# K projection in plain f32 from shared weight units, with the side matmuls of a hybrid attention block moved, on eight cores

## What was changed

- K is computed by one plain f32 matmul per product in place of three f32r ones (`keys`). Its weights come in eight 1 MB units that hold both column blocks for two k tiles (`w_k`, `keys_blocked`); the first is loaded in halves. K0's last two k tiles are run ahead of K1's, and `s_k0` tells ScalarE that K0 is done.
- x turned comes four k tiles at a time (the first four in three pieces), and ScalarE only weights it into a second buffer. The high and low parts of K's weights and of x are gone.
- The tables and `line` are issued by ScalarE's queue and no more by SyncE's.
- The queries' turn, the scores, the combining, `gated_turn` and `b_turn` stand later, and ahead of an even k tile in all cases.
- B0 and B1 use banks 4 and 5 and wait for all eight exponentials; X0 waits for H1 to have left, and no more for B1.

```diff
-FIRST_PART = " ".join(f"K{b}.{m}" for m in range(KT // 2) for b in range(2)) + """
+FIRST_PART = " ".join(f"K0.{m}" for m in range(KT // 2)) + """
...
-BANK = {"Q0": 0, "Q1": 1, "C0": 2, "H0": 0, "C1": 2, "H1": 0, "B0": 2, "B1": 3, "V0": 4, "V1": 5}
+BANK = {"Q0": 0, "Q1": 1, "C0": 2, "H0": 0, "C1": 2, "H1": 0, "B0": 4, "B1": 5, "V0": 4, "V1": 5}
-BANK_BEFORE = {"H0": "Q1", "C1": "C0", "H1": "H0", "B0": "C1", "B1": "C1", "X0": "B1"}
+BANK_BEFORE = {"H0": "Q1", "C1": "C0", "H1": "H0", "X0": "H1", "V0": "B0", "V1": "B1"}
...
+STREAM = (0, 1, 2, 3, 6)
+RAW_PLACES += [("ring", 6, 0, K_END), ("rot", 0, 0, LAST["K0"]), ("rot", 1, 0, K_END)]
+XT = 2
...
+for _w in "T0 K0 K1 T1 F K2 F F K3 T2 S0 F K4 S1 F K5 T3 S2 F K6 S3 F K7".split():
+    if _w == "F":
+        LOADS.append(("U", _later.pop(0)))
...
-Q_TURN_AT = ("C0", 3, 2)
+Q_TURN_AT = ("H0", 1, 0)
-SCORE_AT = {("H0", 0, 1): 0, ("H0", 1, 1): 1, ("H0", 2, 1): 2, ("H0", 3, 1): 3,
-            ("C1", 0, 1): 4, ("C1", 1, 1): 5, ("C1", 2, 1): 6, ("C1", 3, 1): 7}
-COMBINE_AT = {("H0", 1, 2): 0, ("H0", 2, 2): 1, ("H0", 3, 2): 2, ("C1", 0, 2): 3,
-              ("C1", 1, 2): 4, ("C1", 2, 2): 5, ("C1", 3, 2): 6, ("H1", 0, 2): 7}
-GATED_TURN_AT = {("C1", 2, 0): 0, ("B0", 2, 0): 1}
-B_TURN_AT = {("B1", 1, 0): 0, ("X0", 0, 1): 1}
+SCORE_AT = {("H0", 2, 0): 0, ("H0", 3, 0): 1, ("C1", 0, 0): 2, ("C1", 1, 0): 3,
+            ("C1", 2, 0): 4, ("C1", 3, 0): 5, ("H1", 0, 0): 6, ("H1", 1, 0): 7}
+COMBINE_AT = {("H0", 3, 2): 0, ("C1", 0, 2): 1, ("C1", 1, 2): 2, ("C1", 2, 2): 3,
+              ("C1", 3, 2): 4, ("H1", 0, 2): 5, ("H1", 1, 2): 6, ("H1", 2, 2): 7}
+GATED_TURN_AT = {("C1", 2, 2): 0, ("B1", 0, 0): 1}
+B_TURN_AT = {("B1", 2, 0): 0, ("X0", 0, 2): 1}
...
             def load_turned(m):
-                if XT_FREE[m] > 0:
-                    sp.wait_ge(s_used, XT_FREE[m])
+                if m >= XT:
+                    sp.wait_ge(s_xt_weighted, UK * (m - XT + 1))
+                    sp.wait_ge(s_own, OWN_MADE[UK * (m - XT) + UK - 1])
...
+            def turned_weighted(k):
+                wait_turned(act, k)
+                n = k // UK
+                if XT_FREE[n] > 0:
+                    act.wait_ge(s_used, XT_FREE[n])
+                act.activation(xt[n % XT][:, k % UK, :], xt_raw[n % XT][:, k % UK, :], ACT.Copy,
+                               scale=norm_col(k)).then_inc(s_xt_weighted, 1)
...
             def keys_out(b):
-                act.wait_ge(s_used, LAST[f"K{b}"] + 1)
                 if b == 0:
+                    act.wait_ge(s_k0, 1)
                     act.wait_ge(s_rstd, 2 * ST)
+                else:
+                    act.wait_ge(s_used, K_END)
...
-            for m in range(KT // 2):
-                turned_hi(m)
-                hi(UNIT_OF["K0", m])
-                hi(UNIT_OF["K1", m])
...
+            for u in range(K_END):
+                for kk in range(2):
+                    turned_weighted(2 * u + kk)
...
+                if 3 <= u < 3 + ST:
+                    x_square(u - 3)
...
-            for m in range(KT // 2):
-                turned_lo(m)
-                lo(UNIT_OF["K0", m])
-                lo(UNIT_OF["K1", m])
...
+            def keys(u, b, kk):
+                k = 2 * u + kk
+                for t in range(ST):
+                    ins = pe.matmul(bank[:, 4 * b + t, :], xt[k // UK % XT][:, k % UK, t * P:(t + 1) * P],
+                                    k_rows(w_raw, u, kk)[:, b, :], start=k == 0, stop=k == KT - 1)
+                return ins
...
+            def all_tokens(u):
+                for kk in range(2):
+                    pe.wait_ge(s_xt_weighted, 2 * u + kk + 1)
+                    wait_k_rows(pe, u, kk)
+                    if u == K_END - 1:
+                        continue
+                    keys(u, 0, kk)
+                    if u == 0 and kk == 0:
+                        pe.wait_ge(s_vectors, 1)
+                    ins = keys(u, 1, kk)
+                if u == K_END - 1:
+
+                    keys(u, 0, 0)
+                    keys(u, 0, 1).then_inc(s_k0, 1)
+                    keys(u, 1, 0)
+                    ins = keys(u, 1, 1)
                 ins.then_inc(s_used, 1)
...
-                if m == 0:
-                    pe.wait_ge(s_exp, HEADS)
...
+                    if name in ("B0", "B1"):
+                        pe.wait_ge(s_exp, HEADS)
```

More of the change, by code:

```diff
@@ L96 @@
 ORDER = {b: n for n, b in enumerate(BLOCKS)}
-K_END = LAST["K1"] + 1
+K_END = LAST["K0"] + 1
 SIDE = (6, 7)
@@ L124, with slots @@
 RING = 16
-STREAM = 5
-RAW_PLACES = [("ring", n, 0, NEVER) for n in range(STREAM, RING)]
+STREAM = (0, 1, 2, 3, 6)
+RAW_PLACES = [("ring", n, 0, NEVER) for n in range(RING) if n not in STREAM]
 RAW_PLACES += [("keys", n, 0, UNIT_OF["Q0", 3]) for n in range(2)]
-RAW_PLACES += [("ring", n, K_END, NEVER) for n in range(STREAM)]
+RAW_PLACES += [("ring", n, K_END, NEVER) for n in STREAM]
 RAW_PLACES += [("rot", 1, LAST["X0"] + 1, NEVER), ("q", 0, UNIT_OF["O2", 0] + 1, NEVER)]
-RAW_FULL = len(RAW_PLACES)
-RAW_PLACES += [("rot", n / 2, 0, LAST["K0"] + 1 if n < 2 else K_END) for n in range(4)]
-RAW_PLACES += [("ring", 4.5, 0, K_END)]
+RAW_LATER = len(RAW_PLACES)
+RAW_PLACES += [("ring", 6, 0, K_END), ("rot", 0, 0, LAST["K0"]), ("rot", 1, 0, K_END)]
 HI_PLACES = [("rot", 1, UNIT_OF["C0", 3], NEVER), ("q", 0, LAST["C1"] + 1, NEVER)]
[L135 to L144, removed]
+OWN_MADE = [2 * next(end for end in (1, 2, 4, 8, 12, 16) if k < end) for k in range(KT)]
+XT = 2
+XT_RAW, XT_WEIGHTED = (0, 1), (2, 3)
+XT_FREE = [0] * XT + [UNIT_OF["K0", 2 * m + 1] + 1 for m in range(KT // UK - XT)]
+def slots(places, later, units):
     free, turns = [p[2] for p in places], [0] * len(places)
@@ L148, in slots @@
     for u in units:
-        own = range(full, len(places)) if WHERE[u][0][0] == "K" else range(full)
+        own = range(later, len(places)) if WHERE[u][0][0] == "K" else range(later)
         n = min((n for n in own if u < places[n][3]), key=lambda n: (free[n], places[n][3]))
@@ L217, in halo_keep, with build @@
     return keep
-def build(nc, x, x_t, columns, line_in, w_in, w_out, w_gate, w_up, w_down, rope_cs, out):
+def build(nc, x, x_t, columns, line_in, w_k, w_in, w_out, w_gate, w_up, w_down, rope_cs, out):
     K = 1024
@@ L386, in build @@
     s_xt = [sem(f"turned_x_loaded{n}") for n in range(XT)]
-    s_xt_hi = sem("turned_x_hi_made")
-    s_xt_lo = sem("turned_x_lo_made")
+    s_xt_first = [sem(f"first_turned_x_loaded{n}") for n in range(2)]
+    s_k_first = sem("first_k_tile_loaded")
+    s_k0 = sem("k0_summed")
+    s_xt_weighted = sem("turned_x_weighted")
     s_own = sem("own_made")
@@ L800, in lo @@
                 dve.tensor_tensor(dst, src, high, ALU.subtract).then_inc(s_lo, 1)
[L802 to L810, removed]
-                                             op1=ALU.subtract).then_inc(s_xt_lo, 1)
             def add_bottom(dst, name):
@@ L1123, in split @@
                 pe.wait_ge(s_lo, SPLIT_NO[u] + 1)
-            def parts(u, kk):
-                cols = slice(kk * NB, (kk + 1) * NB)
-                return w_hi[HI_SLOT[u]][:, cols], w_lo[SLOT[u]][:, cols]
-            def three(dst, rows_, k, u, kk, first, last):
-                hi, lo = parts(u, kk)
-                n = k // 2 % XT
-                pe.matmul(dst, xt_hi[n][:, k % 2, rows_], hi, start=first, stop=False)
-                pe.matmul(dst, xt_hi[n][:, k % 2, rows_], lo, start=False, stop=False)
-                return pe.matmul(dst, xt_lo[n][:, k % 2, rows_], hi, start=False, stop=last)
-            def all_tokens(name, m):
-                u = UNIT_OF[name, m]
-                split(u)
-                pe.wait_ge(s_xt_lo, 2 * m + 2)
-                if u == FIRST["K1"]:
-                    pe.wait_ge(s_vectors, 1)
-                for kk in range(rows_of(name)):
-                    k = rows_of(name) * m + kk
-                    for t in range(ST):
-                        dst = bank[:, 4 * int(name[1:]) + t, :]
-                        ins = three(dst, slice(t * P, (t + 1) * P), k, u, kk, k == 0, k == KT - 1)
+            def keys(u, b, kk):
[11 more added lines that the diff above has]
+                    keys(u, 0, kk)
+                    if u == 0 and kk == 0:
+                        pe.wait_ge(s_vectors, 1)
[5 more added lines that the diff above has]
+                    ins = keys(u, 1, 1)
                 ins.then_inc(s_used, 1)
```

133 lines of the change are left out of this document (69 added, 64 removed).

## The computation

```
xn    = rms_norm(x, attn_norm_w)
proj  = xn @ w_in            # columns: Q 1024, K 1024, V 1024, B 1024, C 1024, H 1024
q, k  = rope(rms_norm per 64 columns)
attn  = softmax(q0 k0) v - lam * softmax(q1 k1) v      # 8 heads, block-causal mask
attn  = rms_norm(attn, subln_w) * (1 - lambda_init)
conv  = B * conv3(C * H)
h     = x + concat(attn, conv) @ w_out
out   = h + (silu(fn @ w_gate) * (fn @ w_up)) @ w_down,  fn = rms_norm(h, ffn_norm_w)
```

## Baseline

| what | value |
|---|---|
| median of 3 runs | 743.45 us (742.03 to 743.82) |
| the profiled execution | 745.43 us |
| its span, first to last instruction of the slowest core | 743.8 us |
| spans of the eight cores | 735.1 to 743.8 us |
| mean granted TensorE clock of the cores | 0.972 to 0.984 |
| busy: TensorE, VectorE, ScalarE, GpSimd | 76%, 20%, 17%, 6% |
| moved by DMA | 219.90 MB, mean 296 GB/s |

### One profiled run, no edit

One profiled execution on the slowest core, in us unless ns is written; L12 is line 12 of the kernel. 1 busy time (PEld: TensorE's weight loads), 2 busy tenths in 40 slices (PEclk: granted clock), 3 DMA queues, 4 the chain that ended last, 5 costly groups with the idle time before them and its releaser, 6 DMA issues.

```text
span 743.8 us, 7153 instructions; the slowest of 8 cores (735.1 to 743.8 us)
## 1 busy us (share of the span) xinstructions
PE 564.9 (76%) x2614; PEld 258.1 (35%) x2614; DVE 147.4 (20%) x219; ACT 127.6 (17%) x189; POOL 45.8 (6%) x57
## 2 busy tenths in 40 slices
PE   3998793979998899999976666666666676666665
PEld 1887572323332388833321122211221221111111
DVE  3322232864436111023111010101010100000000
ACT  3223233422223122202201010101010100000000
POOL 1000021840010100000000000000000000000000
PEclk9999788999999899999999999999999999999999
DMA  8799979994439954699999999999999999999996
GB/s 177 250 223 299 310 240 318 298 332 170 169 133 306 353 228 170 203 336 332 344 341 347 318 343 341 341 337 321 345 341 346 319 331 342 339 344 318 342 343 237
DMA packets 33938, 219.90 MB, mean 296 GB/s; under 512 B 3761, under 2 KB 3761, under 8 KB 9266
## 3 DMA queue, kind: packets, MB, share of 16 engines
q1 hardware_dynamic: 33826, 218.94, 88.6%
q10 hardware_dynamic: 80, 0.52, 0.3%
HBM read 218.92 MB, written 0.52 MB: 295 GB/s over the span
## 4 chain that ended last, share of the span: by engine, by line
SPq 39%; PE 31%; DMA 21%; DVE 4%; issue 2%; ACT 2%; POOL 1%; DVEq 0%; ACTq 0%; POOLq 0%
SPq L484 38%; DMA w_raw<-in_w_gate 9%; PE bank L1214 6%; DMA w_raw<-in_w_in 5%; PE bank L1197 5%; DMA w_raw<-in_w_down 4%; PE bank L1133 3%; PE bank L1135 2%; PE bank L1134 2%; PE bank L1164 2%; DMA x_nat<-in_x 2%; PE bank L1185 2%; PE bank L1166 2%; PE bank L1165 2%; PE bank L1201 2%
## 5 line engine op out<-in xcount | busy, mean ns | idle before, releaser
L1214 PE MATMUL bank<-w_raw,fn_t 128*64 128x512 f32 x704 | 170.0, 607 | 82.5 <-DMA w_raw<-in_w_up 44.4
L1214 PE MATMUL bank<-w_raw,hid_t 128*64 128x512 f32 x352 | 86.0, 606 | 46.9 <-DMA w_raw<-in_w_down 46.9
L1214 PEld LDWEIGHTS bank<-w_raw,fn_t 128*64 128x64 f32 x704 | 51.2, 137 | 191.3 <-issue 191.0
L625 ACT ACTIVATE bottom<-bank 64x512 f32<-64x512 f32 x40 | 23.8, 594 | 373.5 <-PE bank L1214 362.6
L1214 PEld LDWEIGHTS bank<-w_raw,hid_t 128*64 128x64 f32 x352 | 25.5, 137 | 107.1 <-issue 107.0
L1133 PE MATMUL bank<-w_hi,xt_hi 128*128 128x512 f32 x128 | 53.5, 418 | 11.7 <-DVE w_lo L800 11.7
L1134 PE MATMUL bank<-w_lo,xt_hi 128*128 128x512 f32 x128 | 52.9, 413 | 0.0
L1135 PE MATMUL bank<-w_hi,xt_lo 128*128 128x512 f32 x128 | 52.7, 412 | 0.0
L1197 PE MATMUL bank<-w_raw,own_t 128*64 128x512 f32 x128 | 42.6, 627 | 0.0
L1214 PE MATMUL bank<-w_raw,own_t 128*64 128x512 f32 x128 | 32.0, 652 | 11.2 <-ACT rot_a L640 11.2
L800 DVE TENSOR_TENSOR w_lo<-w_raw,w_hi 128x1024 fp32r<-128x1024 f32 (+1 forms) x20 | 28.7, 1438 | 55.5 <-ACT w_hi L604 55.3
(11 more groups left out here) (132 smaller groups left out, 405.5 us busy)
## 6 DMA issues: line engine op xcount, KB each, us to landing
w_raw<-in_w_gate SPq DMA_DIRECT2D x44, 1024.0 KB, 32.7
w_raw<-in_w_up SPq DMA_DIRECT2D x44, 1024.0 KB, 34.2
w_raw<-in_w_down SPq DMA_DIRECT2D x44, 1024.0 KB, 33.8
w_raw<-in_w_in SPq DMA_DIRECT2D x40, 1024.0 KB, 10.1
w_raw<-in_w_out SPq DMA_DIRECT2D x16, 1024.0 KB, 7.3
w_raw<-in_w_in SPq DMA_DIRECT2D x16, 512.0 KB, 12.8
xt_raw<-in_x_t SPq DMA_DIRECT2D x8, 512.0 KB, 13.1
x_nat<-in_x SPq DMA_DIRECT2D x4, 1024.0 KB, 24.6
```

Of the source, the lines that this page charges most:

```text
L625: act.activation(bottom[:, n % 2, :], bank[OWN:P, BANK[name], :], ACT.Copy).then_inc(s_bottom, 1)
L1214: ins = pe.matmul(dst, operand[:, k, :], w_raw[SLOT[u]][:, kk * NB:(kk + 1) * NB], start=k < 2, stop=k >= last - 1)
```

## Expected

TensorE's chain was taken to bound the kernel up to V's end, a DMA stream behind it. Terms 4.5 + 1.9 + 5.3 + 8.0 + 3.4 + 1.4 + 1.9 - 2.0 = 24.4 us off 743.45 gave 719.0, range 710 to 735.

## On the chip

The kernel now needs 3.0% less time.

The changed kernel takes 720.68 us (median of 4 executions, 719.75 to 722.12) against 743.5 us; the ratio is 0.9699, with a 95% interval of 0.9676 to 0.9721. The forecast was 719.0 us. The profiled execution took 720.07 us with a span of 718.4 us on core 5, 25.4 us less than before. That is the first result. The experiments ran later, on three chips; which chip gave the first result is not recorded. Two of the three ran the change as it stands. On one it was worth 0.3%, on the other nothing by the slowest core. Where one die of a chip ran at a lower clock than the other, an execution takes some per cent longer whatever the kernel, so ratios and intervals leave such executions out (nearly all of the third group of experiments, which has none for that reason), while the medians given are over all executions of a kernel.

A forecast was written before the change was run, and what follows sets the result against it.

The forecast's parts named there:

- K's first product: Start of K: with 0.75 MB and one weighting ahead, the first product comes at 11.5 us, before at 15.0.
- K's length with its slow start: K stage: 128 products at 0.87 us take 111.3 us, and the start at half clock costs 1.9 us more.
- K's end, Q0's start: From K to Q0: K ends at 124.7 us and Q0 follows without a gap, before at 129.24; gain 4.5 us.
- queries' turn in time: Turn moved one and a half units later: key chain in time by under 2 us, 3.90 us wait gone; gain 5.3 us.
- a unit with scores and combining: Side matmuls at even k tiles: such a unit takes 5.54 us, not 6.53; eight scores gain 8.0 us.
- X0's wait for B1: At X0: with B in banks 4 and 5, the wait for B1's result goes; gain 1.9 us.
- new waits at the gated turns: First gated turn (C1.2) and H1's copies come later: between 0 and 5 us of loss, taken as 2.0 us.
- X0, V's end: TensorE chain: X0 starts at 230 us, V ends at 292 us, against V's end at 316.2 before.
- V's end to the end of the span: Behind V: a fixed number of units at a fixed rate, places full as before, so all 24.4 us reach the end.
- the 0.91: K's product by the skill's four-pass rule: 0.91 us, K 116.2 in place of 111.3 us, the sum 5 us worse.
- the 1.05: Rival: a full-width f32 product costs 1.05 us in K's stream too; 23 us, 742, no change; chance 0.05.
- rival 4: Clock falls in the dense K stage; at 13/16 K takes 137 us and the time is 745; chance 0.04.

The follow-up runs named there:

- e11: Changed kernel with the queries' turn back at its old place (C0.3, k tile 2): 750.88 us, 2.8 us over e9.
- e10: Changed kernel with the eight scores ahead of k tile 1 of their unit in place of k tile 0: 755.54 us, 7.5 us over e9.
- e12: Changed kernel with B0 and B1 back in banks 2 and 3 and their old waits: 750.21 us, 2.2 us over e9.
- e8: Changed kernel with the gated turns half a unit and one unit later, e3 repeated beside e5: 737.24 us, ratio 0.9922 to the kernel before.
- e2: Changed kernel with the side matmuls' old places and B's old banks, so plain f32 K alone: median 756.2 us against 743.13 for the kernel before.
- e5: Changed kernel, unchanged, on the second group's chip: 739.94 us against 742.16 for the kernel before, ratio 0.9968.
- e6: Changed kernel with x weighted by 0 for K, same instructions and loads: 724.83 us, ratio 0.9756 to the kernel before, 15.1 us under e5.
- e9: Changed kernel, unchanged, as the third group's reference on another chip: 748.06 us against 747.64 for the kernel before.
- e1: Kernel before with only the change's side matmul places, B's banks and their waits; K stays f32r: 728.57 us against 743.13, ratio 0.9802.
- e3: Changed kernel with the first gated turn half a unit later and the second one unit later: 735.01 us, ratio 0.9885 to the kernel before.
- e4: Changed kernel with 28 of K's 128 products left out: 713.01 us, ratio 0.9633 to the kernel before.
- e7: e1 with e3's gated turns, one later unit per pair of K units in place of two, x's natural pieces earlier: 712.34 us, ratio 0.9583.

## Looking back

### Why the prediction was right, and where it wasn't

| step | forecast | first result, slowest core | what settles it |
|---|---|---|---|
| K's first product | 11.5 us | 9.37 | trace |
| K's length with its slow start | 113.2 us | 113.1 | trace |
| K's end, Q0's start | 124.7 us | 122.5 | trace |
| queries' turn in time | by under 2 us | by 0.9 us | trace, e11 |
| a unit with scores and combining | 5.54 us | 5.54 | trace, e10 |
| X0's wait for B1 | 1.9 us gone | gone | e12 |
| new waits at the gated turns | 2.0 us | 1.25 + 1.79 + 3.2 of clock = 6.2 | trace; e8 finds 2.4 and 3.9 |
| X0, V's end | 230, 292 us | 232.7, 292.9 | trace |
| V's end to the end of the span | as before | 427.6 before, 425.5 after | nine traces |
| clock in K | 1.00 | 1.00; 0.83 to 0.94 in the experiments | e2, e5, e6, e9 |

**The chain passes one to one.** From V's end to the end of the span the traces have 427.6 (before), 425.5 (after), 427.6 (e1), 428.5 (e2), 430.0 (e3), 429.0 (e4), 431.0 (e5), 430.7 (e6) and 428.2 us (e7), while V's end itself goes from 280.8 to 322.0. So the account of places and units held, within 5.5 us, over 41 us of V's end.

**The mechanism held, but the closeness of the sum is luck in part.** The gain by stretches, slowest core of each kernel:

| stretch | forecast, us | measured, us |
|---|---|---|
| Q0's start | 4.5 | 6.8 |
| Q0 to X0 | 19.9 | 15.0 |
| X0 to V's end | 0 | 1.5 |
| V's end to the end of the span | 0 | 2.1 |
| span | 24.4 | 25.4 |

The product at full width took 0.86 us, and neither the 0.91 nor the 1.05 that stood against it. K started 2.1 us earlier than forecast: tables on ScalarE's queue let `broadcast_line` run at 4.59 us, not at 8.57, and the first 0.75 MB were there before 9.4. The term of the new waits was mis-sized by 4.2 us and lies outside its own 0 to 5. The forecast had the two gated rows missing their places by at most a microsecond, and it put no clock on that wait, though it did on two others. Their rows come later: VectorE's rows for the first turn stand behind head 3's share and behind ScalarE's four copies of H0, which stand behind head 3's exponential. Moving the turns by half a unit and by one takes both waits away (e8). The low clock came on three of eight cores (the other five need 1.6 to 4.8 us less from Q0 to X0), and the slowest core sets the time. The 1.5 us behind X0 are the same kind of term on the other side: before, X0's wait for B1 also had low clock behind it (0.79 from 254 to 262 us), and the forecast counted the wait alone. The 2.1 us of the tail were not forecast and are not explained; the median fell by 22.8 us where the profiled span fell by 25.4.

**The step that failed beyond the first result is rival 4's condition.** The forecast took K's clock from one execution, 1.00 at 40 of 40 us busy, gave a lower clock 0.04, and priced it at 26 us. The mechanism exists: e6 shows it by taking only the data away. Its price on those chips was 12 to 14 us of K on the slowest cores of the first two groups (125.6 to 127.4 us against 113.1) and 18 to 19 us on the die at 0.83 of the third. From there the first result's 22.8 us of gain become 2.2 us (e5) and none (e9). On e5's chip the account by spans is 737.5 - 718.4 = 19.1 us: 12.5 up to K's end, 1.1 from there to V's end, 5.5 behind V, where 56 of O's records take 13.90 us against 12.17. That last part is not K's: e6, with K at 1.00, has 430.7 us behind V too, and a clock of 0.88 to 0.91 from 290 to 320 us. How much of the 5.5 the clock makes is not shown.

**Which half brings the gain.** By the first result's traces the side half is worth 125.26 - 110.24 = 15.0 us (Q0 to X0, 1.9 of it Q0's clock, which K's half gives) and K's half 6.8 us plus those 1.9. e1 measured 14.6 us for the side half where the clock is low. K's half turns round there: e2's V ends 5.8 us later than before's. And the 6.8 us are those of the slowest cores: before, Q0 starts at 120.3 to 129.2 us on the eight cores, after at 120.5 to 122.5, so plain f32 K starts Q0 no earlier on the best cores but takes away the spread. K's half itself holds two things, plain f32 and an order of loads with x's natural pieces earlier. e7 keeps the f32r matmuls, takes such an order, and starts Q0 at 109.8 us at a clock of 0.90, earlier than plain f32 does at 1.00. So plain f32 is not what lets Q0 start early; the order does, and plain f32 K then is the longer work. K's half by itself was not measured where K keeps 1.00; there its gain is read from the trace alone.

**Still open.** Why K has 1.00 in the first result and less in the experiments. It is not K's new form alone, as the f32r K had a higher clock there too (0.92 to 0.96 against e1's 0.84 to 0.94). The chip or its condition at that time could do it; no run varies either. Whether the kernel before would have lost more with a K that waits less was seen only in e7.

### What to carry to other kernels

Trading f32r products with split operands for plain f32 ones gives VectorE and ScalarE back and costs over a quarter more TensorE work (87 us became 111). It also makes the stage TensorE's, with no slack for a lowered clock: here that gained 6.8 us at 1.00 and lost at 0.85 (e2). A stage that looks slow because of its matmuls may wait for the order of its loads: with x's pieces moved forward and later weights back, and the gated turns later, V ended 17.5 us earlier than in e1, with the old arithmetic (e7). Small matmuls belong between pairs of half-width ones (1.0 us each time here), and a step that is moved should be placed with what it waits for, because a wait of 1.25 us cost 4.5 on the slowest core with the clock behind it, and the slowest core sets the time.

### What the runs showed of the hardware that was not expected

- The same dense f32 stage was granted 1.00 on all eight cores in the first result and 0.83 to 0.94 on three chips later; the records stood 0.43 or 0.52 us apart.
- After the same wait of 1.25 us three cores of a chip got a lower clock (1.2 GHz for 4 us on core 5), and five stayed at 2.4 GHz.
- All zeros in the stationary operand raised the clock in K from 0.87 to 1.00 and took 15.1 us off, with the same instructions and the same bytes moved (e5, e6). A timing with zeroed inputs would have shown a gain that real data doesn't have.
- A full-width f32 product in a stream takes two records 0.43 us apart, 0.86 us, with its 0.19 us weight loads covered.
